# An adaLN encoder trunk on eight cores: opening without two transfers, and conv, layer norm and p2 stages in another order and split

## The edit

Three parts. In the opening `x_loc` is no longer loaded: the rows are copied in reverse from the window (GpSimd and ScalarE), turned by TensorE and copied into `x` by ScalarE. The mask is no longer 98 x 512 but two rows, spread over 98 partitions by a matmul. `ident` is loaded at the start, and `keep_clock`, a filler of matmuls, is shortened at one place and moved to another bank. In the conv stage half of the last GpSimd tile goes to VectorE; the mean is summed by TensorE straight from `y`; subtract, square and sum run in two halves. In p2 the columns are done one half after the other, each quarter by a matmul of its own, and VectorE multiplies each quarter by the gate in an instruction of its own; VectorE's first residual waits for `p2_first`.

```diff
...
@@ -213,6 +213,7 @@
         maskt = at("maskt", [P, S], F32, offset_of["gate_2"])
+        mask_rows = at("mask_rows", [2, S + LOCAL], F32, offset_of["bias"] + 4 * S * 6)
         tab = at("tab", [N_BUCKETS, 32], F32, offset_of["gate_2"] + 4 * S)
@@ -256,8 +257,11 @@
-
-        consts_in, xl_in, rel_out, c_in = (sem(n) for n in ("consts_in", "xl_in", "rel_out", "c_in"))
+        X_AT, MASK_AT = (2, 3), 1
+
+        consts_in, rel_out, c_in = (sem(n) for n in ("consts_in", "rel_out", "c_in"))
+        x_reversed, x_turned, x_copied, mask_mm, mask_ready = (sem(n) for n in ("x_reversed", "x_turned", "x_copied", "mask_mm",
+                                                                               "mask_ready"))
         rel_back = [sem(f"rel_back{half}") for half in range(2)]
...
@@ -380,6 +385,8 @@
+
+        CONV_ORDER = (0, 2, 4, 1, 3, 6, 5, 7)
 
@@ -508,12 +515,14 @@
 
+            pool.wait_ge(x_pair_in[0], 16)
+            G.tensor_copy(h_f[:, 0:4], xt[:, 0:4, S - 1:S - 1 - LOCAL:-1]).then_inc(x_reversed, 1)
             for g in range(3):
...
                 pool.wait_ge(glu_done, m + 1)
-                for half in range(2):
+                for half in range(2 if m < DK - 1 else 1):
                     if n:
@@ -530,6 +539,7 @@
             act.dma_start(prm[:, 0:EARLY_COLS], params[:, 0:EARLY_COLS]).then_inc(prm_in, 16)
+            act.dma_start(ident[:], consts[:, RELS:RELS + P]).then_inc(ident_in, 16)
 
@@ -566,16 +576,26 @@
             load_ln_exp()
+            act.dma_start(mask_rows[:], key_mask).then_inc(mask_in, 16)
             act.dma_start(onehot[:], consts[0:N_BUCKETS, 0:RELS]).then_inc(consts_in, 16)
...
             act.wait_ge(setup, 3)
+            def copy_x(pair):
+                act.wait_ge(x_turned, pair + 1)
+                A.activation(x[0:LOCAL, S * pair:S * (pair + 1)], psum[0:LOCAL, X_AT[pair]], ACT.Copy).then_inc(x_copied, 1)
+
...
                                  ACT.Square).then_inc(squared, 1)
-            act.dma_start(ident[:], consts[:, RELS:RELS + P]).then_inc(ident_in, 16)
-            act.dma_start(maskt[0:LOCAL], key_mask).then_inc(mask_in, 16)
+                if pair == 0:
+                    copy_x(0)
+            act.wait_ge(x_reversed, 1)
+            A.activation(h_f[:, 4:8], xt[:, 4:8, S - 1:S - 1 - LOCAL:-1], ACT.Copy).then_inc(x_reversed, 1)
+            act.wait_ge(mask_mm, 1)
+            A.activation(maskt[0:LOCAL], psum[0:LOCAL, MASK_AT], ACT.Copy).then_inc(mask_ready, 1)
+            copy_x(1)
             act.wait_ge(stat_mm, 1)
@@ -590,6 +610,7 @@
 
+                act.wait_ge(x_turned, m // 4 + 1)
                 A.activation(h_f[:, m], xt[:, m, S - 1:S - 1 - LOCAL:-1], ACT.Identity, bias=mod_col(0, SH1, m))\
@@ -603,7 +624,7 @@
 
-                act.wait_ge(mask_in, 16)
+                act.wait_ge(mask_ready, 1)
                 act.wait_ge(rel_read, 2)
@@ -639,7 +660,6 @@
             tile_of(7)
-            act.dma_start(x[0:LOCAL], x_loc).then_inc(xl_in, 16)
             act.dma_start(tokm[:], tok_mask).then_inc(tok_in, 16)
@@ -847,6 +867,8 @@
                     act.wait_ge(sums_read, POOL_TILES.index(m) + 1)
+                    if m == DK - 1:
+                        act.wait_ge(conv_summed, DK + 1)
                 else:
@@ -872,9 +894,10 @@
 
-            act.wait_ge(centred, 1)
-            A.activation(y_sq[:].rearrange("p m t -> p (m t)"), y[:].rearrange("p m t -> p (m t)"), ACT.Square)\
-             .then_inc(y_squared, 1)
+            for half in range(2):
+                act.wait_ge(centred, half + 1)
+                A.activation(y_sq[:, 4 * half:4 * half + 4].rearrange("p m t -> p (m t)"),
+                             y[:, 4 * half:4 * half + 4].rearrange("p m t -> p (m t)"), ACT.Square).then_inc(y_squared, 1)
             act.wait_ge(var_mm, 1)
@@ -945,12 +968,25 @@
 
+            def turn_x(pair):
+
+                pe.wait_ge(ident_in, 16)
+                pe.wait_ge(x_reversed, pair + 1)
+                for m in range(4):
+                    last = nc.tensor.transpose(psum[0:LOCAL, X_AT[pair], P * m:P * (m + 1)], h_f[:, 4 * pair + m], ident[:])
+                last.then_inc(x_turned, 1)
+
             pe.wait_ge(setup, 3)
-            keep_clock(1, 2)
+            keep_clock(1, 5)
             pe.wait_ge(c_in, 16)
...
                 M(psum[:, half], ones[0:1], c_sb[:, S * half:S * (half + 1)], start=True, stop=True).then_inc(c_mm, 1)
-            keep_clock(4, 2)
+            keep_clock(2, 5)
+            turn_x(0)
+            pe.wait_ge(mask_in, 16)
+            pe.wait_ge(cact_ready, 2)
+            M(psum[0:LOCAL, MASK_AT], mask_rows[:, S:S + LOCAL], mask_rows[:, 0:S], start=True, stop=True).then_inc(mask_mm, 1)
+            turn_x(1)
             for n in range(4):
@@ -959,7 +995,7 @@
               start=True, stop=True).then_inc(rel_mm, 1)
-            keep_clock(2, 2)
+            keep_clock(2, 5)
 
...
@@ -1231,7 +1271,7 @@
 
-                for half in range(2):
+                for half in range(2 if i < 3 else 1):
                     pe.wait_ge(pool_prod, 2 * i + half + 1)
@@ -1251,17 +1291,25 @@
 
-            def tile_sum(n, done):
+            def mean_of(tiles):
+
+                for m in tiles:
+                    n = CONV_ORDER.index(m)
+                    pe.wait_ge(conv_done, n + 1)
+                    last = M(psum[:, PT_AT, 0:T_LAST], ones[:], y[:, m], start=(n == 0), stop=(n == DK - 1))
+                return last
+
+            sum_taps(2)
+            mean_of(CONV_ORDER[:4])
+            sum_taps(3)
+            mean_of(CONV_ORDER[4:7])
+            keep_clock(1, RES_AT[0])
+            mean_of(CONV_ORDER[7:]).then_inc(sum_mm, 1)
+            keep_clock(2, RES_AT[0])
+            for n in range(2):
                 pe.wait_ge(tiles_summed, n + 1)
-                M(psum[:, PT_AT, T_LAST * n:T_LAST * (n + 1)], ones[:], ln_s[:, 2 + n], start=True, stop=True)\
-                 .then_inc(done, 1)
-
-            sum_taps(2)
-            sum_taps(3)
-            keep_clock(2, RES_AT[0])
-            tile_sum(0, sum_mm)
-            keep_clock(2, RES_AT[0])
-            tile_sum(1, var_mm)
+                last = M(psum[:, PT_AT, T_LAST:2 * T_LAST], ones[:], ln_s[:, 2 + n], start=(n == 0), stop=(n == 1))
+            last.then_inc(var_mm, 1)
             keep_clock(2, RES_AT[0])
@@ -1278,13 +1326,17 @@
             last.then_inc(halo_mm, 1)
-            for k in range(DK):
-                for c in range(2):
-                    M(psum[OWN * c:OWN * (c + 1), RES_AT[c]], h_f[:, k, 0:OWN],
-                      raw_half(HALF["p2", c, k // 4])[:, S * (k % 4):S * (k % 4 + 1)], start=(k == 0), stop=False)
             for c in range(2):
-                last = M(psum[OWN * c:OWN * (c + 1), RES_AT[c]], ones[32 * c:32 * c + 1, 0:OWN], row_t[32 * c:32 * c + 1],
-                         start=False, stop=True)
+                for k in range(DK):
+                    for g in range(2):
+                        at_ = S * (k % 4) + 2 * P * g
+                        M(psum[half_rows(g), RES_AT[c], 0:2 * P], h_f[:, k, 0:OWN],
+                          raw_half(HALF["p2", c, k // 4])[:, at_:at_ + 2 * P], start=(k == 0), stop=False)
+                for g in range(2):
+                    last = M(psum[half_rows(g), RES_AT[c], 0:2 * P], ones[32 * c:32 * c + 1, 0:OWN],
+                             row_t[32 * c:32 * c + 1, half_cols(g)], start=False, stop=True)
+                if c == 0:
+                    last.then_inc(p2_first, 1)
             last.then_inc(half_used, 4)
@@ -1382,7 +1434,7 @@
                 dve.wait_ge(rel_back[half], 16)
-                dve.wait_ge(mask_in, 16)
+                dve.wait_ge(mask_ready, 1)
                 heads = bias[0:LOCAL, 4 * half:4 * half + 4, FAR_KEYS:S]
@@ -1480,14 +1532,16 @@
                 if r == 0:
-                    dve.wait_ge(xl_in, 16)
+                    dve.wait_ge(x_copied, 2)
                 gate = gates[r % 2]
...
                         dve.wait_ge(down_mm, 1)
+                    elif r == 2 and c == 0:
+                        dve.wait_ge(p2_first, 1)
                     else:
                         dve.wait_ge(half_used, ends[c])
-                    s, p = slice(S * c, S * (c + 1)), OWN * c if r >= 2 else 0
+                    s = slice(S * c, S * (c + 1))
                     if r == 1 and c == 1:
@@ -1496,8 +1550,13 @@
                         V.tensor_tensor(xn[0:t, q], xn[0:t, q], gate[0:t, q], ALU.mult).then_inc(dve_step, own.tick())
+                    elif r == 2:
+                        for g in range(2):
+                            q = slice(S * c + 2 * P * g, S * c + 2 * P * (g + 1))
+                            V.tensor_tensor(xn[0:t, q], psum[half_rows(g), RES_AT[c], 0:2 * P], gate[0:t, q], ALU.mult)\
+                             .then_inc(dve_step, own.tick())
                     else:
-                        V.tensor_tensor(xn[0:t, s], psum[p:p + t, RES_AT[c]], gate[0:t, s], ALU.mult)\
```

(51 more changed lines are left out.)

## The computation

```python
c_act = silu(c)
for layer in (0, 1):
    sh1, sc1, g1, sh2, sc2, g2 = split(c_act @ ada_w[layer] + ada_b[layer], 6)
    h = rmsnorm(x, norm_g[layer, 0]) * (1 + sc1) + sh1
    y = diff_attention(h, ...) if layer == 0 else conformer_conv(h, ...)
    x = x + g1 * y
    h = rmsnorm(x, norm_g[layer, 1]) * (1 + sc2) + sh2
    x = x + g2 * conv_ffn(h, w_up, w_dw, b_dw, w_down)   # 1024 -> 2 x 2816 -> 1024
return rmsnorm(x, final_g)

def conformer_conv(h):
    a = h @ w_pw1 + b_pw1                       # "p1"
    a = a[:, :1024] * sigmoid(a[:, 1024:])
    a = causal_dwconv(a, w_dw) + b_dw           # 31 taps
    return silu(layernorm(a, ln_g, ln_b)) @ w_pw2 + b_pw2   # "p2"
```

## Where the time went without the edit

| | before |
|---|---|
| median of 3 runs | 477.87 us (477.72 to 478.9) |
| the profiled execution | 478.35 us |
| its span, slowest core | 476.5 us (cores: 471.5 to 476.5) |
| TensorE busy | 437.7 us (92%) |
| VectorE / ScalarE / GpSimd busy | 275.8 / 157.7 / 34.2 us |
| weight queue (q1) | 151.27 MB, 93.6% of 16 engines' span |
| ScalarE's queue (q10) | 1.91 MB, 2.2% |

### One profiled run, no edit

The page is one execution under the profiler, slowest core; times in us unless marked ns, Lnnn a source line. Parts: engine busy times, 40 slices in busy tenths (PEclk is TensorE's granted clock), DMA queues, the critical chain, the costliest instruction groups (busy, mean ns, idle before and its releaser), DMA issues. The chain is left out here.

```text
span 476.5 us, 8049 instructions; the slowest of 8 cores (471.5 to 476.5 us)
## 1 busy us (share of the span) xinstructions
PE 437.7 (92%) x3305; PEld 260.9 (55%) x3305; DVE 275.8 (58%) x591; ACT 157.7 (33%) x371; POOL 34.2 (7%) x22
## 2 busy tenths in 40 slices
PE   9899989986997998999999999659978899999996
PEld 3378763664666633443434554437754367776663
DVE  0899641999885641566576512529677813575312
ACT  5444362315423304332423301401225233332511
POOL 0000000000000000100000000009650000002000
PEclk9999999999898999999999999959999989999999
DMA  8999999999999999999999999999999999999981
GB/s 244 322 333 297 267 318 346 332 334 342 338 339 346 342 339 325 339 339 349 331 346 339 338 330 337 331 340 338 339 342 336 332 331 335 336 330 336 335 290 40
DMA packets 23082, 153.69 MB, mean 322 GB/s; under 512 B 2693, under 2 KB 3901, under 8 KB 4870
## 3 DMA queue, kind: packets, MB, share of 16 engines
q1 hardware_dynamic: 21168, 151.27, 93.6%
q10 hardware_dynamic: 1878, 1.91, 2.2%
HBM read 152.89 MB, written 0.27 MB: 321 GB/s over the span
## 5 line engine op out<-in xcount | busy, mean ns | idle before, releaser
L1333 DVE CUSTOM_DVE_ANT_0 ada_buf<-ada_buf,cact,prm 128x1024 f32<-128x1024 f32 x96 | 119.0, 1279 | 23.9 <-DMA ada_buf<-ada_w 23.8
L997 PE MATMUL psum<-raw,h_f 128*98 128x512 f32 x208 | 91.8, 592 | 0.3 <-ACT h_f L647 0.3
L1538 DVE SCALAR_TENSOR_TENSOR taps<-psum,prm,taps 128x96 f32<-128x96 f32 (+1 forms) x176 | 38.7, 292 | 64.4 <-ACT taps L805 64.4
L997 PEld LDWEIGHTS psum<-raw,h_f 128*98 128x98 f32 x208 | 33.3, 165 | 48.7 <-issue 48.3
L1159 PE MATMUL psum<-raw,h_f 128*64 128x256 f32 x480 | 56.4, 388 | 0.0
L1159 PEld LDWEIGHTS psum<-raw,h_f 128*64 128x64 f32 x480 | 33.5, 139 | 18.8 <-issue 3.7
L1148 PE MATMUL psum<-raw,h_f 128*32 128x128 f32 x960 | 32.5, 291 | 7.9 <-DMA raw<-w_halves 7.5
L805 ACT ACTIVATE taps<-psum,prm 128x96 f32<-128x96 f32 (+1 forms) x88 | 29.6, 417 | 30.4 <-PE psum L1130 16.9
L1148 PEld LDWEIGHTS psum<-raw,h_f 128*32 128x32 f32 x960 | 27.2, 116 | 15.2 <-DMA raw<-w_halves 8.4
L507 POOL TENSOR_TENSOR diag<-ident,mod 128x512 f32<-128x512 f32 x8 | 8.5, 1067 | 354.2 <-DVE mod L1333 209.0
L921 PE MATMUL psum<-w_hi,hk_hi 128*128 128x512 f32 x64 | 27.7, 432 | 4.2 <-ACT v L701 3.8
(11 more groups left out here) (164 smaller groups left out, 537.8 us busy)
## 6 DMA issues: line engine op xcount, KB each, us to landing
raw<-w_halves SPq DMA_DIRECT2D x92, 1024.0 KB, 33.1
ada_buf<-ada_w SPq DMA_DIRECT2D x48, 1024.0 KB, 27.5
xt<-x_win SPq DMA_DIRECT2D x2, 1024.0 KB, 7.7
raw<-w_halves SPq DMA_DIRECT2D x4, 512.0 KB, 30.3
bias<-rel_scratch ACTq DMA_DIRECT2D x2, 294.0 KB
x<-x_loc ACTq DMA_DIRECT2D x1, 392.0 KB
prm<-params ACTq DMA_DIRECT2D x1, 320.5 KB, 10.1
out<-xn SPq DMA_DIRECT2D x1, 256.0 KB, 2.0
```

The lines of the kernel that those rows point to most:

```text
L997: last = M(psum[0:t, bank], h_f[:, k, 0:t], raw_half(h)[:, cols], start=(k == 0), stop=(k == DK - 1))
L1333: op = V.tensor_tensor_reduce(place[:, j], place[:, j], cact[:], 1.0, col("ada_b", mod_at(layer, part, m)), ALU.mult, ALU.add, mod_col(lay ...
L1538: op = V.scalar_tensor_tensor(out=tap, in0=psum[:, TR_AT[c % 2], t_in * j + back:t_in * j + back + t], scalar=col("ff", w), in1=tap, op0=A ...
```

## Measured

The kernel needs nearly the same time, 0.49% more.

The change makes the kernel slower: 481.14 us (median of 4 runs, 480.53 to 481.77) beside 478.38 us before (4 runs), a ratio of 1.0049 with a 95% interval of 1.0034 to 1.0065. The profiled execution took 481.03 us, its span is 479.2 us on core 4 (cores: 474.2 to 479.2).

A forecast was written before the change was run, and what follows sets the result against it. The prediction took the weight stream to bound the kernel: 1.8 us from fewer bytes plus 0.5 us slack make 2.3 us, so 475.6 us (range 473.2 to 477.4); the remaining 1.7 of TensorE's 4.0 us gain becomes waiting.

The forecast's parts named there:

- The added turns and copies delay the first norm by 0.7 us: In the opening: the added turns and copies may delay the first norm by some 0.7 us, covered by the stream.
- The way to the other side: Opening: longer ScalarE and TensorE order releases first weight buffers later, stream gap about 3 us, 479.2 us; chance of slower 0.08.
- 0.6 MB less are 1.8 us: Opening: dropping the transfers of x's residual rows and the mask lets p1 weights land about 1.8 us earlier, at 322 GB/s.
- The taps and the norm give 2.5 us: Conv stage, from the taps to the scaled rows: shorter reduce, shared Pool tile and overlapping halves save 2.5 us.
- the split p2 costs 0.3: In p2: splitting brings little; four gate products of quarters instead of two of halves cost some 0.3 us.
- The end follows the stream: Last products: the stream was full until the last weights, so TensorE's earlier arrival doesn't speed it; the end moves 2.3 us.
- its slack is only 0.5 us: At the end: last weights land at 469.7 us, the last two weight rows begin at 470.2, a slack of 0.5 us.

## Review

### Why the prediction was wrong

The prediction was 475.6 us, 2.3 us faster; measured were 481.14 us beside 478.38, 0.49% slower. The main cause is one small transfer that the opening now waits for, and the work that the change puts behind this wait. The identity matrix (64 KB), needed only from the attention on before, is now needed by TensorE's first turn of x, and it was put third in ScalarE's queue: issued at 1.7 us, it landed 14.0 us later. With the change's opening put alone into the kernel before, the cores ended 4.6 us later (474.7 beside 470.1 us); with that one transfer issued first in SyncE's queue, where it lands in 2.3 us, they ended at 469.9, a difference of 4.8 us from the place of one load. The wait alone doesn't explain it: put into the kernel before, without the turns and copies behind it, it cost nothing (470.9 beside 470.8 us). The wait and the added work together start the first product so late that the queued weights run out. The page "DMA: Bandwidth & Descriptors" of the Trainium skill (section "Queues, rings and completion order") says that each DMA engine takes turns between the queues' rings, a packet at a time, and goes through one ring in order. The traces agree with that: third in its ring, behind the load of the parameters, which took 9.6 us, and beside SyncE's ring of 1 MB transfers, it took 14.0 us; first in its ring 2.3 us. How much of the 14.0 us comes from its place in the ring and how much from the traffic beside it, the runs don't separate.

Step by step:

- **The added turns and copies delay the first norm by 0.7 us, a guess, and the stream covers it.** This is the step that failed. I guessed at the added matmuls and copies and left out the arrival of what they wait for. The k product started 7.3 us late (29.0 instead of 21.7 us, mean of eight cores). TensorE waited 5.3 us for the identity on the slowest core (4.2 to 5.7 on the eight), and on that core its granted clock from 12 to 24 us was 0.60 instead of 1.00 and the sums of squares took 5.9 us instead of 3.7. On the four cores whose clock didn't fall in the profile they took 4.6 to 5.0 us, k started 1.3 us earlier, and the cores ended 2.9 us earlier, in the mean of one execution. By the page "TensorE: Matmul & The Clock Gate" of the Trainium skill (section "What's actually happening") the clock follows how busy the engine has been; the trace agrees on four cores, where the fall stands right behind the wait, while on the other four the profile records none after waits of 4.2 to 5.4 us, though there, too, the first passes of the sums took 0.85 us each and the later ones 0.43.
- **The stream's cover has a limit.** SyncE can issue nothing between some 67 us and the first buffer that VectorE gives back behind k, q and the first scores (92 us before, 98 after). With only the wait put in, k started 2.1 us late, the stream kept 337 GB/s and the time didn't change. 3.0 us late, with 0.6 MB less in the queue, which alone empties it 1.8 us sooner, it fell to 312 GB/s from 84 to 120 us; 7.3 us late to 283. That hole is 5.7 us of transfers. The way to the other side that I named, a gap of about 3 us and 479.2 us, was this mechanism; I gave it too little, in size and in chance (0.08).
- **0.6 MB less are 1.8 us.** Right in size: with the two transfers left out, and zeros in their place, the kernel took 0.9959 of the time, 2.0 us less (interval 1.0 to 2.9). But the change as built doesn't get it. The turns and the mask's matmul stand ahead of the sums of squares in TensorE's order, and with the identity there in time k still starts about 3 us late; on nearly every core TensorE then waits 0.9 to 3.3 us for the mask's rows, a second small load; the hole that this leaves takes the saving back (469.9 and, with the whole change, 470.9 and 470.2 us, beside 470.1 and 470.8).
- **The taps and the norm give 2.5 us, the split p2 costs 0.3.** The first term was mis-sized; taps and norm gave 1.0 us. From the last p1 product to the first up1 product the stretch took 41.97 us before and 41.32 after, 0.65 us less. The taps gave 0.45 us and the split p2 took 0.36, as forecast. The norm gave 0.56: the mean came 1.1 us sooner, but then two filler matmuls that stand ahead of the sum of squares, as they did before, took 3.6 us (granted clock 0.50 from 360 to 362 us; 1.9 us before, at 1.00), and the sum, whose input was ready at 361.56 us, began at 362.45. Put alone into the kernel before, this part changed nothing (470.2 beside 470.1 us).
- **The end follows the stream, and its slack is only 0.5 us.** The last weights did move with the stream, from 469.7 to 472.6 us, and the last products with them. That a shorter stream would bring the conv part out was not borne out: with the transfers left out the time with it was 0.9958 of that before, and 0.9959 without it, the median core 0.8 us earlier and the mean 0.3. Whether 0.65 us are simply below what these runs can tell stays open.

### What to carry to other kernels

When a change makes an early instruction depend on a small transfer, cost its arrival and not its bytes: look where it stands in its queue and what the other queues carry then. In a kernel that lives on a stream of prefetches, ask when the issuing engine runs out of buffers and what releases them; a delay ahead of that point is free as long as the queued transfers last (2.1 us cost nothing here) and is paid for beyond it (starting k 3.9 us later still cost 4.8), and a saving of bytes ahead of it can be lost in the same gap. Where a filler that should keep the clock up stands ahead of an instruction that others wait for, price it at the lower clock too: here it held the sum up by 0.9 us. No run here moves or removes it.

### What the runs showed of the hardware that I had not expected

- The same 64 KB transfer took 2.3 us as the first of SyncE's queue, 9.1 us from an issue at 11.0 us in ScalarE's, and 14.0 us as the third of ScalarE's, issued at 1.7 us.
- In one execution of the kernel with only the wait put in, TensorE kept its higher clock over waits of 1.3 to 3.3 us on five cores (sums of squares: 3.70 us) and lost it over waits of 2.9 to 4.3 us on three (5.1 to 5.4 us). So the length of the wait alone doesn't say whether the clock falls.
- The hole in the stream shows on all eight cores, at 258 to 301 GB/s, while before they lay between 330 and 341.
